# Row operands of the expert and merge products moved to the weights' address remainder by 256

## The diff under test

Two small buffers of the experts' stage are allocated behind `ys`, no longer between the `w2` weights and the row operands. In the merge a buffer of 64 bytes per partition that nothing uses is placed ahead of `oh`.

```diff
@@ stage_experts
     wh = R.wh + [c.sb("wh_w2", [P, HK, D], F32R)]
     wl = R.wl + [c.sb("wl_w2", [P, HK, D], F32R)]
-    zero = c.sb("zero", [P, 64])
-    idx = c.sb("idx", [P, 1], I32)
     xg = c.sb("xg", [P, D])
     xh = c.sb("xh", [P, DK, P], F32R)
     xl = c.sb("xl", [P, DK, P], F32R)
...
     hh = c.sb("hh", [P, HK, P], F32R)
     hl = c.sb("hl", [P, HK, P], F32R)
     ys = c.sb("ys", [P, D])
+    zero = c.sb("zero", [P, 64])
+    idx = c.sb("idx", [P, 1], I32)
@@ stage_merge
     den = c.sb("den", [P, 2, 3, HEADS])
     orow = c.sb("orow", [P, 2, HEADS, HD])
+    c.sb("edge", [P, 16])
     oh = c.sb("oh", [P, 2, HEADS, P], F32R)
     ol = c.sb("ol", [P, 2, HEADS, P], F32R)
```

## The program it belongs to

```python
def forward(x, pos, conv_prev, attend):
    ...
        h = h + y                                   # y: the mixer's output product
        h = h + hierarchical_moe(rmsnorm(h, norm_ffn[layer]), ...)
...
def merge_by_denominator(outs, lses):
    w = jax.nn.softmax(jnp.stack(lses, axis=0), axis=0)
    return jnp.einsum('gbsh,gbshc->bshc', w.astype(outs[0].dtype), jnp.stack(outs, axis=0))
...
    def expert_block(args):                         # 128 rows of one expert
        xb, e = args
        return (jax.nn.silu(xb @ w1[e]) * (xb @ w3[e])) @ w2[e]
```

## Where the time went without the edit

| what | value |
|---|---|
| measured time, median of 3 | 2416.43 us (2415.47 to 2417.03) |
| profiled execution, span from first to last instruction | 2417.2 us |
| TensorE: matmul busy, weight load busy | 2260.8 us (94%), 1984.2 us (82%) |
| VectorE, ScalarE, GpSimd busy | 1267.3, 996.9, 303.6 us |
| mean granted TensorE clock | 0.966 of full speed |
| DMA moved | 426.61 MB, mean 176 GB/s |

### Its profile

The page is one execution under the profiler, slowest core; times in us unless marked ns, Lnnn a source line. Parts: engine busy times, 40 slices in busy tenths (PEclk is TensorE's granted clock), DMA queues, the critical chain, the costliest instruction groups (busy, mean ns, idle before and its releaser), DMA issues. The chain is left out here.

```text
span 2417.2 us, 36101 instructions
## 1 busy us (share of the span) xinstructions
PE 2260.8 (94%) x12484; PEld 1984.2 (82%) x12485; DVE 1267.3 (52%) x2049; ACT 996.9 (41%) x1587; POOL 303.6 (13%) x226
## 2 busy tenths in 40 slices
PE   7999999699999997999999999998996999999991
PEld 7999988578888886879999999996885888888870
DVE  4434453655557744436545555543656445475545
ACT  5111122345557643212344444445443445465542
POOL 0000000001101111113222222213001000111003
PEclk9999999799999998999999999998997999999995
DMA  5011130547759884542343343446425557788566
GB/s 185 27 53 53 44 112 36 206 179 299 291 207 392 328 285 133 195 148 75 120 108 95 109 135 109 126 114 226 163 81 205 193 228 266 271 317 301 212 194 239
DMA packets 212378, 426.61 MB, mean 176 GB/s; under 512 B 34864, under 2 KB 87856, under 8 KB 208944
## 3 DMA queue, kind: packets, MB, share of 16 engines
q1 hardware_dynamic: 191360, 349.90, 41.8%
q0 software_dynamic: 12704, 46.14, 5.6%
q10 hardware_dynamic: 8208, 29.13, 3.0%
HBM read 350.15 MB, written 85.48 MB: 180 GB/s over the span
## 5 line engine op out<-in xcount | busy, mean ns | idle before, releaser
L1080 DVE TENSOR_TENSOR raw_low_w<-raw_w,raw_high_w 128x2048 fp32r<-128x2048 f32 x128 | 287.2, 2284 | 25.7 <-ACT raw_high_w L1006 24.0
L1679 PE MATMUL hd_pj<-lb_xh,lr_wh 128*128 128x384 f32 (+1 forms) x768 | 270.8, 353 | 5.0 <-PEq L1337 3.5
L1679 PE MATMUL hd_pj<-lb_xh,lr_wl 128*128 128x384 f32 (+1 forms) x768 | 252.6, 329 | 0.0
L1679 PE MATMUL hd_pj<-lb_xl,lr_wh 128*128 128x384 f32 (+1 forms) x768 | 252.5, 329 | 0.0
L1006 ACT ACTIVATE raw_high_w<-raw_w 128x2048 fp32r<-128x2048 f32 x120 | 223.0, 1911 | 21.7 <-DMA raw_w<-in_expert_w 21.5
L1080 DVE TENSOR_TENSOR e_wl_w<-raw_w,e_wh_w 128x2048 fp32r<-128x2048 f32 x64 | 143.8, 2288 | 159.1 <-ACT e_wh_w L1006 159.1
L229 PE MATMUL cv_pp<-lx_xh,lx_wh 128*128 128x384 f32 (+1 forms) x576 | 189.6, 329 | 3.0 <-DVE lx_wl L420 3.0
L229 PE MATMUL cv_pp<-lx_xh,lx_wl 128*128 128x384 f32 (+1 forms) x576 | 188.5, 327 | 0.0
L229 PE MATMUL cv_pp<-lx_xl,lx_wh 128*128 128x384 f32 (+1 forms) x576 | 188.5, 327 | 0.0
L940 PE MATMUL e_py<-e_wh_w,e_hh 128*128 128x512 f32 x416 | 169.8, 408 | 7.1 <-issue 7.1
L940 PE MATMUL e_pa<-raw_high_w,e_xh 128*128 128x512 f32 x416 | 166.0, 399 | 6.5 <-DVE e_xl L1090 5.5
(11 more groups left out here) (286 smaller groups left out, 4687.1 us busy)
## 6 DMA issues: line engine op xcount, KB each, us to landing
raw_w<-in_expert_w SPq DMA_DIRECT2D x96, 2048.0 KB, 11.8
s_ys<-e_ys ACTq DMA_DIRECT2D x52, 512.0 KB, 6.2
s_ys<-e_zero SPq DMA_DIRECT2D x32, 512.0 KB
lr_wr<-in_w_heads SPq DMA_DIRECT2D x32, 512.0 KB, 5.5
mg_og<-s_og SPq DMA_DIRECT2D x24, 520.0 KB, 4.5
h<-in_conv_w_in_t SPq DMA_DIRECT2D x7, 1536.0 KB, 6.7
s_og<-hd_ob SPq DMA_DIRECT2D x16, 520.0 KB, 6.3
hd_vb<-out_o_v SPq DMA_DIRECT2D x16, 512.0 KB, 7.6
```

The costliest lines, as they stand in the source:

```text
L1080: op = dve.tensor_tensor(wl[m][:, k, :], raw[m][:, k, :], wh[m][:, k, :].bitcast(F32), ALU.subtract)
L1679: mm = pe.matmul(pj[x % 2][:, 0:cn], w[:, q % 2, k, :], v[:, k, c0:c0 + cn], start=(k == 0 and m == 0), stop=(k == DK - 1 and m == 2))
```

## On the chip

The edit saved 0.57% of the run time.

The change makes the kernel faster: 2,401.98 us (median of 4, 2,399.17 to 2,403.79) against 2,415.95 us (median of 4, 2,411.84 to 2,417.03), a ratio of 0.9943 with a 95% interval of 0.993 to 0.9957, so 14.0 us less. The profiled executions span 2,402.0 and 2,417.2 us. The forecast was 2,396 us.

The account below looks back on a forecast made before the run. The prediction took TensorE's product step to set the pace: 21.7 us from the experts and 0.6 from the merge, together 22 us, with the likeliest end put a little above the full sum at 2,396 us, 2,389 to 2,417 in 8 of 10 cases.

Parts of the forecast that it names:

- The step that carried the forecast: Expert products, 0.2329 us apart, come down to the convolution's 0.2271: 5.8 ns on each of 3,744 products.
- The rival: Experts: the 5.8 ns come from weight transfers, VectorE and ScalarE, not addresses; 2,418 us; within 0.2% 0.21, slower 0.05.
- the sum: Experts and merge together: 21.7 us and 0.6 us, about 22 us saved in the whole kernel.
- new waits for expert weights that come too late: Experts: such waits, or half a remainder effect, would leave less than 22 us, so the likeliest end was put a little higher.
- 21.7 for the experts: Expert stage: 3,744 products at 5.8 ns less each save 21.7 us.
- The merge: Merge: with `oh` moved by 64 bytes, 416 products save 1.5 ns each, 0.6 us.

## Afterwards

### Why the prediction was right, and 6 us too low

**The main cause.** The forecast was 2,396 us, from 2,416, and 2,402.0 were measured, 14.0 us less than before. In the experts TensorE multiplies without a pause, so that the step from one 128x512 product to the next sets the time, and this step depends on where the stationary rows lie from the moving weights by 256 bytes. The change made the distance a multiple of 256: the mean step fell from 233.0 to 233.3 ns before to 226.9 to 228.7 ns after, and a steady expert block from 18.09 to 17.69 us (layer 0) and 17.73 us (layer 1). Runs on the chip held against one another:

| distance by 256: up and gate rows / down rows | mean step, up and gate / down, ns | steady block, us |
|---|---|---|
| 32 / 32 (before) | 233.0 to 233.3 / 233.0 | 18.09 |
| 0 / 0 (after) | 226.9 to 228.7 / 227.2 to 228.5 | 17.69, 17.73 |
| 0 / 0, small buffers in their old place, with 224 bytes of padding | 226.9 to 228.7 / 228.5 | 17.73 |
| 0 / 0, all buffers 32 bytes further on | 227.0 to 228.7 / 227.8 to 227.9 | 17.72 |
| 64 / 128 | 233.3 to 233.4 / 233.0 to 233.1 | 18.11 |
| 0 (an odd multiple of 256) / 96 | 227.8 to 228.7 / 234.3 | 17.91, 17.89 |

The third row shows that the place of the small buffers changes nothing by itself, the fourth that moving all addresses together changes nothing, the fifth and sixth that 64, 96 and 128 are as bad as 32 and that 256 is enough. The last two rows are one execution each.

**The step that carried the forecast held.** It read 0.2329 us per expert product against 0.2271 for the convolution's product of the same shape, whose rows and weights lie in blocks of 4,096 bytes, and concluded that the experts would come down to that. They did, to 0.2267 in the same stretch. The Trainium skill, "TensorE: Matmul & The Clock Gate", section "Back-to-back issue gap", gives N / 2.4 + 2.5 ns as the isolated gap of single products on a warm array, an estimate of 215.8 ns at 512 columns by that page, and about 131 ns per product for a stream of weight loads and products, both with no term for addresses. No stretch read here came down to either. By the table, the 6 ns between the two kinds of steps go with the distance of the two operands.

**The rival fell.** The strongest case against the forecast held that the 6 ns were the price of transfers and of VectorE and ScalarE beside the products. The same block before and after shows ScalarE busy 14.08 us in both, VectorE 13.98 and 13.76, DMA at a share of 0.23 and 0.25, the clock at 1.00 (the 2.4 GHz level) in both, and a step that differs by 6 ns.

**What was mis-sized is the sum: 22 us forecast, 14.0 measured.** The forecast named new waits for expert weights that come too late, but allowed only 2 us for them: it put the likeliest end 20 us below. The terms as the traces have them: layer 0 has 25 blocks, which at 0.40 us are 10.0 us, and layer 1 has 27, at 0.36 us 9.7. That is 19.7 us where the forecast had 21.7 for the experts, since a product of a steady block gained 5.6 ns (layer 0) and 5.0 ns (layer 1) in the mean, and not 5.8. Of these 19.7 us the stages show 7.6 and 6.4, so 5.7 us were given back, in this pair of executions.

Nearly all of it went into blocks in which one expert follows at once on another: these took 18.41 us before (776.78 to 795.19) and 18.42 after (771.25 to 789.67), whatever the products cost, and further blocks joined them. The stretches view of the two, before and then after (length; busy us of PE, weight load, DVE, ACT, POOL; clock, DMA share, GB/s):

```profile
776.78:795.19 18.41, 18.38 (x84) 14.66 (x85) 15.71 (x10) 13.94 (x11) 2.03 (x2) 1.00 1.04 399
771.25:789.67 18.42, 17.98 (x85) 14.66 (x85) 15.72 (x10) 13.95 (x11) 2.18 (x2) 1.00 1.04 399
```

The DMA engines are taken up for the whole block in both (a share of 1.04), at the same 399 GB/s: three weights of 2,048 KB, 512 KB of gathered rows and 512 KB of results are 7.34 MB, which at that rate take 18.4 us, an estimate that meets both. Ahead of such blocks ScalarE waits for weight transfers, in layer 1 19.4 us before (11.0 and 8.4) and 31.6 after (20.6 and 11.0); VectorE waits for ScalarE, and the rows' low part, behind the weights in VectorE's queue, comes late for TensorE. With only the first half of each expert weight loaded, in layer 1 alone, its blocks of this kind came down to 17.73 us and the stage from 499.4 to 495.7 us. So the loss in layer 1 is the weights' transfer, and neither ScalarE's nor VectorE's own work, which was unchanged in that run; for layer 0, where no load was halved, the same DMA rate before and after speaks for it.

**The merge** was forecast at 0.6 us. Its median step did fall, from 230 to 227 ns, but the stage took 127.0 us before and 127.7 after, and between 124.9 and 129.3 in other runs with the same product; 0.6 us can't be seen in that.

### What to carry to other kernels

Where a run of matmuls is limited by TensorE and its step is longer than that of an equal product elsewhere in the same trace, compare the two operands' addresses: place stationary and moving operand a multiple of 256 bytes apart, with padding or by moving odd-sized buffers behind them. This was shown for fp32r products of 128x512 with a new weight load each, and for no other form. Read the step from starts, as the busy share was 94% before and 93% after and tells nothing of it. And before a saving per block is multiplied by the blocks, look for blocks that something else already holds at their length: here it was the weight transfer, and it took back 5.7 of 19.7 us.

### What the runs showed of the hardware that was not expected

- The settled step of a 128x512 fp32r product with a new weight load each is 227 ns or 230 to 235 ns, by the distance of its two operands by 256 bytes. Off a multiple of 256 the means are close to one another: 233.0 to 233.3 ns at 32, 233.3 to 233.4 at 64, 234.3 at 96, 233.0 to 233.1 at 128. Only the merge at 192 had a lower median, 230 ns. Distances that are no multiple of 32 were not tried.
- Each weight load (median 188 ns before and after) overlaps the product ahead of it, so by the records rows and weights are read at the same time. The Trainium skill, "SBUF — State Buffer", section "A bandwidth-pool intuition that's wrong (but worth ruling out)", lists a second, independent read port for the weight load; taken alone it would let no such dependence be expected, and the runs show 6 ns of it. Which part of the path the two share no run here shows.
- Even at a distance of 0 the first products behind the transposes are unsettled. In layer 1 after, the steps of a gate product begin with 314, 235, 234, 235, 225, 230, 236, 229, 232, 231 ns before they stay at 226 and 227, so these ten gain next to nothing on the kernel before (2.40 us, and 2.41 before), and the down product begins likewise; how long that lasts separates a block of 17.73 from one of 17.69 us. What sets it was not tried.
